# Expert layers: second product in halves, the next gather in two parts, the last pair outside the loop

## Chip, cores and metric

One core of a Trainium2 chip (trn2) runs the kernel; the other cores take no part. The metric is the device time of one execution in microseconds (us).

## What is computed

A generative backbone of two blocks in float32 on 512 tokens of 1024 features (and 256 context tokens). The first block has two attention layers, the second block has a recurrent and convolutional layer and a conformer layer. Behind each of the two layers of the second block comes a mixture of experts, and that is what the change touches:

```
def _ec_moe(h, router, w1, w3, w2):
    bsz, n, _ = h.shape
    cap = EC_CAPACITY * n // N_EXPERTS          # 64
    probs = jax.nn.softmax(jnp.einsum('bnd,de->ben', h, router), axis=1)
    gates, idx = lax.top_k(probs, cap)
    xs = h[bidx, idx]
    a = jnp.einsum('becd,edf->becf', xs, w1)
    g = jnp.einsum('becd,edf->becf', xs, w3)
    y = jnp.einsum('becf,efd->becd', jax.nn.silu(a) * g, w2) * gates[..., None]
    return jnp.zeros_like(h).at[bidx, idx].add(y)
```

There are 16 experts, each takes its 64 best tokens, and w1, w3 and w2 are 1024 x 1024 per expert: 12 MiB of weights an expert, 192 MiB a layer, read once.

## The kernel before

Tokens lie transposed in SBUF: XC is the residual (128 partitions x 8 blocks of features x tokens), HT its normalised form. Engines work on instruction streams of their own and meet at semaphores. The code of each engine is a set of functions in which `me` counts uses of shared buffers (`Count`, with `next_big`, `fills`, `over`, `enter`, `leave`). PSUM has three of them that matter here: two of 128 x 1024 named BIG (use k takes BIG[k % 2]; `big_filled` counts uses that PE filled, `big_free` those that a reader gave back) and PT of 128 x 1024 for transposes (`pt_filled`, `pt_free`).

The expert layer runs over **pairs** of experts, eight a layer (`MOE_PAIRS`), in a hardware loop on PE, ACT, DVE and, with one pair less, SP. With two experts of 64 tokens each a pair fills 128 columns or partitions. For a pair, in PE's order (lines 1200 to 1271, `experts` on PE):

1. W1: `both_experts(..., XS, 0)`, 64 matmuls of 64 columns x 512, the left operand being the gathered tokens XS, the right one streamed from the weights. ACT makes SIL of it (line 1585).
2. Four transposes of the gated one-hot matrix GONEH into PT (line 1234), which DVE copies to GSCAT.
3. W3: the same 64 matmuls. DVE multiplies with SIL into HX (line 2085).
4. `gather()` for the next pair: 64 matmuls of 128 columns x 128, of HTOK (tokens by features) with the one-hot matrix ONEH, into a BIG buffer. ACT copies it to XS (`gathered`, line 1572). The last pair does this too, for a pair that isn't there.
5. Eight transposes of HX into PT (line 1250), which ACT copies to HXT (line 1590).
6. W2 ("second product"): 64 matmuls from HXT into BIG. ACT copies the result to YK (line 1593).
7. Scatter: 16 matmuls of YK blocks with GSCAT (line 1265), two into each of four uses of BIG; DVE adds each, times a modulation, to XC (line 2094).

Matmuls issued through the helper `mm` have line 706 in the profile, and most of the buffers named ARENA are views of one SBUF area.

**Weights.** SP issues all loads in order. A unit is 1 MiB: 256 rows of one weight matrix, split over 128 partitions. A pair has 24 units (8 of W1, 8 of W3, 8 of W2; in each group they alternate between the two experts), and 12 slots form a ring (`MOE_RING`): six in the buffer W, six in ARENA, so six loads each show as "W<-in_exp_w x6" and "ARENA<-in_exp_w x6" (line 596). Each slot has a semaphore `moe_loaded`. PE counts finished units with `unit_done`; the count `unit_used` is raised by the next matmul that PE issues, and SP's load of unit m + 12 waits until unit m is counted:

```
sp.wait_ge(unit_used, i * MOE_UNITS + (base + m - MOE_RING + 1))
load_expert(m % MOE_UNITS, i * 8 + 8 * (m // MOE_UNITS))
```

In `both_experts` PE goes by quarters q of the inner dimension; each quarter takes a unit of either expert and serves all 1024 outputs, and then both units are done:

```
for k in range(2):
    for half in range(2):
        for e in range(2):
            last = mm(out[e * CAP:e * CAP + CAP, half * 512:half * 512 + 512],
                      rows[:, 2 * q + k, e * CAP:e * CAP + CAP],
                      w[e][:, k, half * 512:half * 512 + 512],
                      q == 0 and k == 0, q == 3 and k == 1)
```

Behind the first expert layer comes the conformer layer, the first four units of whose weights take slots that the last pair's W3 units held (line 633); behind the second comes the last norm and the output.

## Time and profile before

| | |
|---|---|
| median of 3 runs | 3248.62 us (3248.2 to 3253.83) |
| the profiled execution | 3254.39 us, its span 3252.6 us |
| TensorE's mean granted clock in it | 0.966 of 2.4 GHz |
| PE matmul, busy | 2936.6 us, 90% |
| DVE, busy | 1225.8 us, 38% |
| ACT, busy | 778.7 us, 24% |
| moved by DMA | 584.21 MB, mean 180 GB/s |
| expert weights, loads | 192 + 192 of 1024 KB |

The profile is of one execution. PE is the matmul engine, PEld its weight load, DVE the vector, ACT the scalar engine, SP the one that issues most loads. Matmuls are pipelined and their ends are modelled, so that a busy PE need not be at its peak. "Idle before" is the time that an engine stood still before an instruction, with what ended it. Times in the timeline are from the span's start.

### The profile page before, as it was taken

The numbers are of one execution on the slowest core, as the hardware profiler recorded it, in microseconds if no ns is written. First come the engines' busy times: TensorE is split into PE (matmuls) and PEld (weight loads), VectorE is DVE, ScalarE is ACT, GpSimd is POOL, SyncE is SP. The second block draws the span as 40 slices with busy tenths as digits, with TensorE's granted clock in tenths as the row PEclk, the third lists the DMA queues.
The fourth block names the chain that finished last, engine by engine and source line by source line (L and its number), as shares of the span: only waits on it lengthen the run. The fifth ranks groups of instructions, "written<-read, shape, count | busy, mean of one in ns | idle before, by whom it ended". The sixth has DMA issues, their size and how long they took to land.

```text
span 3252.6 us, 33869 instructions
## 1 busy us (share of the span) xinstructions
PE 2936.6 (90%) x13400; PEld 1535.2 (47%) x13400; DVE 1225.8 (38%) x2359; ACT 778.7 (24%) x1357; POOL 80.5 (2%) x154
## 2 busy tenths in 40 slices
PE   5999889998999999989898887999998987999998
PEld 2555655654545555554443443444433433444433
DVE  1345564674024465670465543111111533111112
ACT  3223344332022344331352102000002122010011
POOL 0000000000000000010000000000000000000000
PEclk8999999999999999999998888999999988999999
DMA  6122222123113233342111024999996223999996
GB/s 267 51 83 90 70 79 71 65 91 111 65 46 121 95 110 104 105 144 107 43 52 39 0 91 166 409 410 410 410 410 263 78 78 135 409 410 410 410 410 269
DMA packets 139515, 584.21 MB, mean 180 GB/s; under 512 B 10160, under 2 KB 10160, under 8 KB 127248
## 3 DMA queue, kind: packets, MB, share of 16 engines
q1 hardware_dynamic: 118992, 503.60, 39.5%
q0 software_dynamic: 20416, 79.11, 7.3%
q8 instruction: 75, 1.23, 0.2%
q14 instruction: 32, 0.26, 0.0%
HBM read 580.58 MB, written 2.10 MB: 179 GB/s over the span
## 4 chain that ended last, share of the span: by engine, by line
PE 78%; DVE 9%; ACT 6%; DMA 5%; issue 3%; SPq 0%; DVEq 0%; ACTq 0%
PE BIG L706 43%; PE PJ L706 20%; PE BIG L1265 4%; DMA W<-in_exp_w 3%; PE PJ L932 3%; PE PT L911 3%; PE BIG L894 2%; DVE SPILL L1653 2%; PE BIG L898 1%; DMA W<-in_units 1%; ACT ARENA L1400 1%; ACT ARENA L1390 1%; DVE STAT L1792 1%; ACT ARENA L1590 1%; ACT ARENA L1345 0%
## 5 line engine op out<-in xcount | busy, mean ns | idle before, releaser
L706 PE MATMUL PJ<-HT,W 128*128 128x512 f32 (+1 forms) x1792 | 647.2, 515 | 28.2 <-ACT HT L1321 11.3
L706 PE MATMUL BIG<-ARENA 128*64 128x512 f32 (+1 forms) x2688 | 476.1, 459 | 2.5 <-DVE ARENA L2067 2.5
L706 PEld LDWEIGHTS PJ<-HT,W 128*128 128x128 f32 x1792 | 336.1, 192 | 284.4 <-issue 250.5
L706 PE MATMUL BIG<-W,ARENA 128*64 128x512 f32 (+1 forms) x1664 | 371.8, 580 | 39.9 <-ACT ARENA L1590 18.5
L706 PEld LDWEIGHTS BIG<-ARENA 128*64 128x64 f32 (+1 forms) x2688 | 245.9, 162 | 225.2 <-issue 225.2
L706 PE MATMUL BIG<-HT,W 128*128 128x512 f32 (+1 forms) x768 | 330.0, 592 | 14.0 <-ACT HT L1321 5.7
L706 PE MATMUL BIG<-ARENA,W 128*128 128x512 f32 (+1 forms) x832 | 321.0, 548 | 4.9 <-ACT ARENA L1546 4.9
L1400 ACT ACTIVATE ARENA<-PT 128x512 f32<-128x512 f32 (+1 forms) x280 | 150.3, 572 | 471.3 <-PE PT L911 470.0
L706 PEld LDWEIGHTS BIG<-W,ARENA 128*64 128x64 f32 (+1 forms) x1664 | 143.5, 142 | 253.2 <-issue 209.9
L2094 DVE SCALAR_TENSOR_TENSOR XC<-BIG,MOD,XC 128x512 f32<-128x512 f32 x128 | 90.2, 747 | 417.6 <-PE BIG L1265 417.6
L706 PEld LDWEIGHTS BIG<-HT,W 128*128 128x128 f32 x768 | 149.9, 196 | 191.3 <-issue 180.8
L706 PEld LDWEIGHTS BIG<-ARENA,W 128*128 128x128 f32 x832 | 159.4, 192 | 165.2 <-issue 159.2
L1653 DVE CUSTOM_DVE_ANT_0 SPILL<-W,VEC 128x1024 bf16<-128x1024 f32 x164 | 210.0, 1281 | 7.9 <-DMA W<-in_mod_rows 2.4
L1390 ACT ACTIVATE ARENA<-BIG,STAT 128x768 f32<-128x768 f32 (+6 forms) x240 | 174.2, 731 | 56.8 <-DVE STAT L1792 56.2
L1792 DVE TENSOR_REDUCE STAT<-BIG 128x1 f32<-128x768 f32 (+6 forms) x240 | 174.1, 742 | 29.9 <-PE BIG L898 24.9
L911 PE MATMUL PT<-CONST,ARENA 128*128 128x128 f32 x1056 | 157.2, 284 | 17.8 <-ACT ARENA L1400 16.1
L932 PE MATMUL PJ<-ARENA 128*64 128x128 f32 x2112 | 144.2, 279 | 20.8 <-DVE ARENA L1753 5.8
L932 PEld LDWEIGHTS PJ<-ARENA 128*64 128x64 f32 x2112 | 115.2, 137 | 88.7 <-issue 45.5
L911 PEld LDWEIGHTS PT<-CONST,ARENA 128*128 128x128 f32 x1056 | 113.1, 141 | 73.9 <-issue 38.7
L1265 PE MATMUL BIG<-ARENA 128*128 128x512 f32 x256 | 114.5, 600 | 18.7 <-issue 18.7
L1746 DVE TENSOR_SCALAR ARENA<-ARENA,STAT 128x512 f32<-128x512 f32 (+3 forms) x240 | 123.5, 515 | 8.4
L1304 ACT ACTIVATE HT<-XC 128x512 f32<-128x512 f32 (+1 forms) x64 | 42.2, 702 | 299.5 <-DVE XC L1681 288.1
(234 smaller groups left out, 1962.2 us busy)
## 6 DMA issues: line engine op xcount, KB each, us to landing
W<-in_exp_w SPq DMA_DIRECT2D x192, 1024.0 KB, 15.4
ARENA<-in_exp_w SPq DMA_DIRECT2D x192, 1024.0 KB, 17.4
W<-in_units SPq DMA_DIRECT2D x90, 1024.0 KB, 4.9
W<-in_mod_rows POOLq DMA_DIRECT2D x126, 512.0 KB, 3.6
ARENA<-in_bias_b POOLq DMA_DIRECT2D x16, 448.0 KB, 5.0
XC<-in_x SPq DMA_DIRECT2D x1, 3072.0 KB, 25.3
W<-in_mod_vectors POOLq DMA_DIRECT2D x2, 1024.0 KB, 11.2
out_t<-HT SPq DMA_DIRECT2D x8, 256.0 KB, 2.2
```

What stands on the lines that cost most here:

```text
L706: ins = pe.matmul(out, lhsT, rhs, start=start, stop=stop)
L894: pe.matmul(BIG[h][:, N - (b - a) * P:N], Q[rows, i % 2, t * P:t * P + P], keys[rows, a * P:b * P], start=True, stop=True)
L911: last = pe.transpose(PT[:, a:a + P], PROB[:, h, y * P:y * P + P], const("ident"))
L932: last = pe.matmul(PJ[use_o[0]][head * HD:head * HD + HD, 0:P], V[:, buf_of[i], tile, head * HD:head * HD + HD], PTS[:, at:at + P], start= ...
L1265: last = pe.matmul(BIG[k_use % 2][:, half * N:half * N + N], YK[:, m * P:m * P + P], GSCAT[:, :], start=True, stop=True)
L1304: act.activation(HT[:, k, 0:n], XC[:, k, 0:n], ACT.Square).then_inc(squares, 1)
L1390: act.activation(PROB[:, h, 0:b - a], BIG[h][:, a:b], ACT.Exp, bias=STAT[:, c:c + 1], accum_out=STAT[:, 4 + c:5 + c]).then_inc(probs_exp, 1)
L1400: act.activation(PTS[:, a:a + w], PT[:, bank:bank + w], ACT.Copy).then_inc(t_copied, 1)
L1653: dve.tensor_tensor_reduce(SPILL[:, :], MODW[:, row % 2, :], MODV[:, which, :], 1.0, vec("mod_b", at), ALU.mult, ALU.add, MOD[:, at:at + 1 ...
L1746: dve.tensor_scalar(probs, probs, STAT[:, 8 + c:9 + c], None, ALU.mult)\
L1792: dve.tensor_reduce(STAT[:, c:c + 1], out[:, a:b], AX.X, ALU.max, negate=True).then_inc(max_ready, 1)
L2094: ins = dve.scalar_tensor_tensor(XC[:, m, 0:N], BIG[k_use % 2][:, half * N:half * N + N], mod(group, 5, m, 0), XC[:, m, 0:N], ALU.mult, AL ...
```

## The change

Four things, all in the expert layer.

- The second product has its output in two halves (`half_outputs`): all four quarters for columns 0 to 511, then all four again for 512 to 1023. A new semaphore `y_half_filled` tells ACT of the first half, which it copies to YK while PE does the second (`y_half_copied`). W2's units are counted as done in the second half alone.
- The gather for the next pair is cut in two: feature blocks 0 to 3 ahead of the transposes of HX, blocks 4 to 7 behind them. ACT copies HXT first and the gathered tokens afterwards.
- The scatter begins after `y_half_copied`; its fifth product waits for the copy of the second half.
- The loops on PE, ACT and DVE run over seven pairs. The eighth is written out behind them, without a gather, without the next one-hot matrix and without the copy to XS.

```diff
...
@@ -1172,17 +1174,13 @@
                 pe.wait_ge(big_free[(tok_use - 1) % 2], me.over(tok_use - 1))
                 assert not unit["open"] and unit["n"] == ring_base[layer]
-                def gather():
-                    pe.wait_ge(onehot_ready, me.next("onehot_ready"))
-                    k_use = me.next_big()
-                    pe.wait_ge(big_free[k_use % 2], me.over(k_use - 2))
-                    for k in range(KT):
+                def gather(k_use, tiles):
+                    for k in tiles:
                         for t in range(TT):
                             last = mm(BIG[k_use % 2][:, k * P:k * P + P], HTOK[:, t, k * P:k * P + P],
                                       ONEH[:, t, :, :].rearrange("p a b -> p (a b)"), t == 0, t == TT - 1)
-                    last.then_inc(big_filled, 1)
-                    return k_use
+                    return last
                 pe.wait_ge(onehot_ready, me.next("onehot_ready"))
                 halves = []
@@ -1197,8 +1195,32 @@
                     last.then_inc(big_filled, 1)
                     halves.append((k_use % 2, me.over(k_use)))
                 pe.wait_ge(big_free[halves[0][0]], halves[0][1])
-                with pe.Fori(0, MOE_PAIRS) as i:
-                    me.enter(i, dict(PER_PAIR, onehot_ready=1, gates_ready=1))
+                def expert_pair(done, last_pair):
+                    def both_weights(which, q):
+                        w = []
+                        for m in range(8 * which + 2 * q, 8 * which + 2 * q + 2):
+                            rounds = layer * (MOE_ALL // MOE_RING) + (done * MOE_UNITS + m) // MOE_RING + 1
+                            pe.wait_ge(moe_loaded[m % MOE_RING],
+                                       me.value(16 * rounds, 16 * MOE_UNITS // MOE_RING))
+                            w.append(moe_slot(m).rearrange("p (k n) -> p k n", k=2))
+                        return w
+                    def half_outputs(out, half):
+                        for q in range(4):
+                            w = both_weights(2, q)
+                            for k in range(2):
+                                for e in range(2):
+                                    last = mm(out[e * CAP:e * CAP + CAP, half * 512:half * 512 + 512],
+                                              HXT[:, 2 * q + k, e * CAP:e * CAP + CAP],
+                                              w[e][:, k, half * 512:half * 512 + 512],
+                                              q == 0 and k == 0, q == 3 and k == 1)
+                            if half == 1:
+                                unit_done()
+                                unit_done()
+                        return last
                     def both_experts(out, rows, which):
@@ -1206,12 +1228,7 @@
                         for q in range(4):
                             if which == 0 and q == 2:
                                 pe.wait_ge(big_free[halves[1][0]], halves[1][1])
-                            w = []
-                            for m in range(8 * which + 2 * q, 8 * which + 2 * q + 2):
-                                rounds = layer * (MOE_ALL // MOE_RING) + m // MOE_RING + 1
-                                pe.wait_ge(moe_loaded[m % MOE_RING],
-                                           me.value(16 * rounds, 16 * MOE_UNITS // MOE_RING))
-                                w.append(moe_slot(m).rearrange("p (k n) -> p k n", k=2))
+                            w = both_weights(which, q)
                             for k in range(2):
                                 for half in range(2):
                                     for e in range(2):
@@ -1241,7 +1258,11 @@
                     pe.wait_ge(big_free[k_hidden % 2], me.over(k_hidden - 2))
                     both_experts(BIG[k_hidden % 2], XS, 1)
-                    k_next = gather()
+                    if not last_pair:
+                        k_next = me.next_big()
+                        pe.wait_ge(onehot_ready, me.next("onehot_ready"))
+                        pe.wait_ge(big_free[k_next % 2], me.over(k_next - 2))
+                        gather(k_next, range(4))
                     pe.wait_ge(big_free[k_hidden % 2], me.over(k_hidden))
                     m_hid = me.next_pt()
@@ -1249,26 +1270,37 @@
                     for f in range(KT):
                         ins = pe.transpose(PT[:, f * P:f * P + P], HX[:, f * P:f * P + P], const("ident"))
                     ins.then_inc(pt_filled, 1)
-                    pe.wait_ge(big_free[k_next % 2], me.over(k_next))
+                    if not last_pair:
+                        gather(k_next, range(4, KT)).then_inc(big_filled, 1)
                     pe.wait_ge(pt_free, me.pt_over(m_hid))
                     k_use = me.next_big()
                     pe.wait_ge(big_free[k_use % 2], me.over(k_use - 2))
-                    both_experts(BIG[k_use % 2], HXT, 2)
-                    pe.wait_ge(big_free[k_use % 2], me.over(k_use))
+                    half_outputs(BIG[k_use % 2], 0).then_inc(y_half_filled, 1)
+                    half_outputs(BIG[k_use % 2], 1).then_inc(big_filled, 1)
+                    pe.wait_ge(y_half_copied, me.next("y_half_copied"))
+                    y_use = k_use
                     for m2 in range(4):
                         k_use = me.next_big()
                         if k_use >= 2:
                             pe.wait_ge(big_free[k_use % 2], me.over(k_use - 2))
                         for half in range(2):
                             m = 2 * m2 + half
+                            if m == 4:
+                                pe.wait_ge(big_free[y_use % 2], me.over(y_use))
                             last = pe.matmul(BIG[k_use % 2][:, half * N:half * N + N], YK[:, m * P:m * P + P],
                                              GSCAT[:, :], start=True, stop=True)
                             if m == 0:
                                 last.then_inc(unit_used, unit["open"])
                                 unit["open"] = 0
                         last.then_inc(big_filled, 1)
-                    me.leave(MOE_PAIRS)
+                with pe.Fori(0, MOE_PAIRS - 1) as i:
+                    me.enter(i, dict(PER_PAIR, onehot_ready=1, gates_ready=1, y_half_copied=1))
+                    expert_pair(0, False)
+                    me.leave(MOE_PAIRS - 1)
+                expert_pair(MOE_PAIRS - 1, True)
             pe.wait_ge(consts_loaded, 32)
             pe.wait_ge(cvec_ready, me.next("cvec_ready", 2))
@@ -1577,22 +1609,30 @@
                     act.wait_ge(big_filled, me.fills(k_use))
                     act.activation(XS[:, 4 * half:4 * half + 4, :].rearrange("p a b -> p (a b)"),
                                    BIG[k_use % 2][:, 0:512], ACT.Copy).then_inc(big_free[k_use % 2], 1)
-                with act.Fori(0, MOE_PAIRS) as i:
-                    me.enter(i, PER_PAIR)
+                def expert_pair(last_pair):
                     me.pt += 1
                     k_use = me.next_big()
                     act.wait_ge(big_filled, me.fills(k_use))
                     act.activation(SIL, BIG[k_use % 2][:, :], ACT.Silu).then_inc(big_free[k_use % 2], 1)
                     me.big += 1
-                    gathered()
                     m_hid = me.next_pt()
                     act.wait_ge(pt_filled, me.pt_fills(m_hid))
                     act.activation(HXT.rearrange("p a b -> p (a b)"), PT[:, :], ACT.Copy).then_inc(pt_free, 1)
+                    if not last_pair:
+                        gathered()
                     k_use = me.next_big()
+                    act.wait_ge(y_half_filled, me.next("y_half_filled"))
+                    act.activation(YK[:, 0:512], BIG[k_use % 2][:, 0:512], ACT.Copy).then_inc(y_half_copied, 1)
                     act.wait_ge(big_filled, me.fills(k_use))
-                    act.activation(YK, BIG[k_use % 2][:, :], ACT.Copy).then_inc(big_free[k_use % 2], 1)
+                    act.activation(YK[:, 512:1024], BIG[k_use % 2][:, 512:1024], ACT.Copy).then_inc(big_free[k_use % 2], 1)
                     me.big += 4
-                    me.leave(MOE_PAIRS)
+                with act.Fori(0, MOE_PAIRS - 1) as i:
+                    me.enter(i, dict(PER_PAIR, y_half_filled=1))
+                    expert_pair(False)
+                    me.leave(MOE_PAIRS - 1)
+                expert_pair(True)
                 return [me.big - 4 + k // 2 for k in range(KT)]
@@ -2070,20 +2110,22 @@
                 onehots(slice(0, 2))
                 me.big += 2
-                with dve.Fori(0, MOE_PAIRS) as i:
-                    me.enter(i, dict(PER_PAIR, onehot_ready=1))
-                    gate = PROBS[:, :, bass.ds(i * 2, 2)].unsqueeze(3).to_broadcast([P, TT, 2, CAP])
+                def expert_pair(these, following):
+                    gate = PROBS[:, :, these].unsqueeze(3).to_broadcast([P, TT, 2, CAP])
                     dve.tensor_tensor(GONEH, ONEH, gate, ALU.mult).then_inc(gates_ready, 1)
                     m_pt = me.next_pt()
                     dve.wait_ge(pt_filled, me.pt_fills(m_pt))
                     dve.tensor_copy(GSCAT, PT[:, 0:N]).then_inc(pt_free, 1)
-                    onehots(bass.ds(i * 2 + 2, 2))
+                    if following is not None:
+                        onehots(following)
                     k_silu = me.next_big()
                     k_use = me.next_big()
                     dve.wait_ge(big_filled, me.fills(k_use))
                     dve.wait_ge(big_free[k_silu % 2], me.over(k_silu))
                     dve.tensor_tensor(HX, SIL, BIG[k_use % 2][:, :], ALU.mult).then_inc(big_free[k_use % 2], 1)
-                    me.big += 1
+                    if following is not None:
+                        me.big += 1
                     me.pt += 1
                     me.big += 1
                     for m2 in range(4):
@@ -2094,7 +2136,12 @@
                             ins = dve.scalar_tensor_tensor(XC[:, m, 0:N], BIG[k_use % 2][:, half * N:half * N + N],
                                                            mod(group, 5, m, 0), XC[:, m, 0:N], ALU.mult, ALU.add)
                         ins.then_inc(big_free[k_use % 2], 1)
-                    me.leave(MOE_PAIRS)
+                with dve.Fori(0, MOE_PAIRS - 1) as i:
+                    me.enter(i, dict(PER_PAIR, onehot_ready=1))
+                    expert_pair(bass.ds(i * 2, 2), bass.ds(i * 2 + 2, 2))
+                    me.leave(MOE_PAIRS - 1)
+                expert_pair(slice(N_EXPERTS - 2, N_EXPERTS), None)
             dve.memset(ROUTER[:, DEPTH * KT * N_EXPERTS:], 0.0)
             dve.memset(CCS[:, 32:64], 0.0).then_inc(cvec_ready, 1)
```

## Rows read from the trace of the kernel before

**Rows 1.** Page, the span in 40 slices: rate of transfers.

```profile
GB/s 267 51 83 90 70 79 71 65 91 111 65 46 121 95 110 104 105 144 107 43 52 39 0 91 166 409 410 410 410 410 263 78 78 135 409 410 410 410 410 269
```

**Rows 2.** Windows: us, busy times of the engines, granted clock, DMA share, GB/s.

```profile
2090.00:2150.00 60.00, 57.67 (x286) 25.68 (x284) 8.70 (x13) 5.27 (x5) 0.00 (x0) 1.00 1.03 409
...
2390.00:2450.00 60.00, 56.51 (x278) 25.20 (x276) 8.65 (x12) 4.59 (x5) 0.00 (x0) 1.00 1.03 409
```

**Rows 3.** Chain of waits: scatter of pairs 2, 3, 6 and 7.

```profile
2127.10 7.16 PE BIG L1265 x16
...
2187.15 7.16 PE BIG L1265 x16
...
2368.20 7.16 PE BIG L1265 x16
...
2429.64 7.16 PE BIG L1265 x16
```

**Rows 4.** Timeline of the second pair, stage one: start, us, engine, line.

```profile
2102.54 7.41 PE L706 MATMUL BIG<-ARENA 128*128 128x128 f32 x64
2102.75 1.22 DVE L2085 TENSOR_TENSOR ARENA<-ARENA,BIG 128x1024 f32<-128x1024 f32 x1 [12.70 <-PE BIG L706]
...
2109.79 1.04 PE L1250 MATMUL PT<-CONST,ARENA 128*128 128x128 f32 x8
...
2110.91 1.02 ACT L1590 ACTIVATE ARENA<-PT 128x1024 f32<-128x1024 f32 x1
...
2111.98 3.65 PE L706 MATMUL BIG<-W,ARENA 128*64 128x512 f32 x16 [1.16 <-ACT ARENA L1590]
```

**Rows 5.** Timeline of the first pair, stage one, and windows as its transfers start.

```profile
2014.13 10.52 PE L706 MATMUL BIG<-W,ARENA 128*64 128x512 f32 x48
2014.24 0.60 ACT L1578 ACTIVATE ARENA<-BIG 128x512 f32<-128x512 f32 x1 [2.98 <-PE BIG L706]
...
2028.60 1.94 PE L706 MATMUL BIG<-ARENA 128*64 128x512 f32 x8
...
2019.00:2020.00 1.00, 1.00 (x8) 0.34 (x6) 0.00 (x0) 0.00 (x0) 0.00 (x0) 1.00 0.35 29
2020.00:2021.00 1.00, 1.00 (x6) 0.29 (x4) 0.00 (x0) 0.00 (x0) 0.00 (x0) 1.00 0.52 164
2021.00:2022.00 1.00, 1.00 (x8) 0.38 (x6) 0.00 (x0) 0.00 (x0) 0.00 (x0) 1.00 1.00 406
```

**Rows 6.** Timeline of the last pair, stage two, and a window as the transfers end.

```profile
3200.92 3.65 PE L706 MATMUL BIG<-W,ARENA 128*64 128x512 f32 x16 [1.17 <-DMA W<-in_exp_w]
...
3213.95 3.65 PE L706 MATMUL BIG<-W,ARENA 128*64 128x512 f32 x16 [1.16 <-ACT ARENA L1590]
...
3229.07 7.16 PE L1265 MATMUL BIG<-ARENA 128*128 128x512 f32 x16 [1.17 <-issue]
...
3234.55 1.41 DVE L2094 SCALAR_TENSOR_TENSOR XC<-BIG,MOD,XC 128x512 f32<-128x512 f32 x2 [0.36 <-PE BIG L1265]
...
3236.16 2.08 PE L706 MATMUL BIG<-HT,CONST 128*32 128x512 f32 x12
...
3218.00:3220.00 2.00, 2.00 (x12) 0.58 (x9) 0.00 (x0) 0.00 (x0) 0.00 (x0) 1.00 0.74 293
```

**Rows 7.** Windows: stops of PE ahead of the stages, and the clock behind them.

```profile
341.00:343.50 2.50, 0.04 (x1) 0.04 (x1) 1.09 (x3) 2.47 (x5) 0.00 (x0) 1.00 0.00 0
343.60:347.00 3.40, 3.40 (x17) 3.40 (x18) 1.02 (x1) 2.30 (x3) 0.00 (x0) 0.50 0.02 5
1130.40:1133.00 2.60, 0.00 (x0) 0.00 (x0) 1.27 (x3) 2.57 (x5) 0.00 (x0) 1.00 0.00 0
1133.20:1140.00 6.80, 6.80 (x62) 6.80 (x63) 1.02 (x1) 2.92 (x4) 0.00 (x0) 1.00 0.00 0
2627.60:2631.20 3.60, 0.00 (x0) 0.00 (x0) 3.38 (x7) 0.00 (x0) 0.00 (x0) 0.91 1.03 421
2631.30:2641.00 9.70, 8.03 (x18) 1.92 (x18) 4.88 (x8) 4.84 (x9) 0.00 (x0) 0.51 0.04 15
```

More of the change, by code:

```diff
@@ L495, in build @@
         filt_summed = sem("filt_summed")
+        y_half_filled = sem("y_half_filled")
+        y_half_copied = sem("y_half_copied")
         half_copied = sem("half_copied")
```

## Prediction

> **What bounds the kernel now.** I read the page's slices of transfer rate first: 409 to 410 GB/s stand through both expert stages, and nowhere else for as long [rows 1]. Then the table of busy time by windows: in an early and in a late stretch of an expert stage the queues have a share of 1.03 and move 409 GB/s, while PE is busy 57.67 and 56.51 of 60 us [rows 2]. Both look full, so the question is which one sets the pace. The chain of waits tells it by the distance between first scatter products of successive pairs: 2187.15 - 2127.10 = 60.05 us early, 2429.64 - 2368.20 = 61.44 us late [rows 3]. A pair's weights are 24 units of 1,048,576 bytes, 25.17 MB, and at 410 GB/s they take 61.4 us (2.557 us a unit). So PE's own pair takes 60.05 us, the weights' 61.4 us. PE starts each stage with 12 units in hand, eats into them at 1.35 us a pair, and waits for weights from the sixth pair on. The transfers never pause between the first released unit and the last one. The end of a stage is therefore: start of the stream + 180 units (192 less the 12 in hand) + what PE does after the last unit lands.
>
> **PE's pair, part by part.** The timelines of a pair show two gaps that the change aims at. The second product starts 1.16 us after the transposes (1.04 us), as ACT copies the gathered tokens first and HXT only then [rows 4]. With the gather in two parts ACT copies HXT (1.02 us) while PE does the second part, half of 7.41 us: this gap goes. The 1.17 us between second product and scatter, idle time in the scatter's row [rows 6], is the copy of YK, as large as that of HXT. With the first half copied in the shadow of the second product's other half (7.0 us), the scatter's first two products need nothing new. Its third waits, through the alternation of the two BIG buffers, for the copy of the second half: 0.60 us for 512 columns [rows 5], under two products at 7.16/16 = 0.45 us: nothing, or 0.1. The transposes still wait for DVE's product (1.22 us), now under the first part of the gather (3.7 us). The second product keeps its 64 matmuls and their 13.95 us (3229.07 - 1.17 - 3213.95), 0.218 us each; only their order changes. PE's pair becomes 60.05 - 1.16 - 1.17 = 57.7 us. That saving of 2.3 us times 16 pairs, and the 7.41 us of the unused gather in each stage's last pair, 52 us in all, I cost at **nothing**: the weights' 61.4 us a pair cover them. In the first pair its last unit is there 3 us before PE wants it (the 12th of the stream is announced at 2020.5 + 30.7 + 1.9 = 2053.1, half 0 wants it 24 products after 2050.8, at 2056.0, both starts worked out below); PE gains 3.65 us on the weights per pair, so it waits from the second pair on, and for 3.65 us a pair.
>
> **What the new order asks of the ring.** The second product now reads its eight units twice, so the first two are given back only after half 0 (32 matmuls) and a quarter of half 1 (8, and 1 more that carries the release): 41 x 0.218 = 8.9 us after its start, against 3.7 us before. First pair of stage one [rows 5]: W1 starts at 2014.13, its first release is 17 products later, at 2017.9, and the transfers grow over 29 and 164 to 406 GB/s in the us after 2019, 2020 and 2021, which I count as a start at full rate at 2020.5, 2.6 us after the release. The 16 units released by W1 and W3 feed the queues until 2020.5 + 16 x 2.557 = 2061.4. The second product would start at 2028.60 + 13.9 (W3) + 3.7 + 1.0 + 3.7 = 2050.8; its first release comes at 2059.7, its data 2.6 us later, at 2062.3. So the queues stand still for **0.9 us** once a stage (bounds 0 and 1.5). **Later pairs.** When the last W2 unit is announced, four units are still under way. By the last pair of stage two, a unit is announced 1.9 us after its data: the wait for W3's last unit ends at 3200.92, eight units are 20.46 us, and the transfers end at 3218 + 0.74 x 2 = 3219.5 [rows 6]. The queues are thus fed until 10.2 - 1.9 = 8.3 us after the announcement; the first release is due after 17 products (3.7 us), its data at 6.3 us. 2.0 us are to spare, so nothing here at full clock. Loads of SP, otherwise, stay in their order; those of the conformer behind stage one need slots of W3, which are released no later.
>
> **The tail after the last unit.** Before: announced at 3219.5 + 1.9 = 3221.4, the next stage's first product at 3236.16 [rows 6]: 14.8 us, since PE reaches the last two units only at 3213.95 + 10.5 = 3224.4. After: half 0 can't end before them, and all of half 1 stands behind them: 1.75 (8 products) + 6.98 (half 1) + 7.16 (scatter) = 15.9 us. That is **+1.1 us** a stage (bounds 0.5 and 1.6). The shorter last pair of PE doesn't help: it only reaches the wait sooner. This waiting unit is also why the 7.41 us of gather bring nothing.
>
> **TensorE's clock.** In the new last pair PE stands still twice for about 3 us, before the third and the fourth quarter of half 0 (units arrive every 5.1 us, a quarter takes 1.75), and in pairs before once for up to 3.65 us. The trace shows what follows such a stop elsewhere [rows 7]: after 2.5 us without a matmul (341.0 to 343.5) the granted clock is 0.50 up to 347; after 3.6 us (2627.6 to 2631.2) with a shorter stop behind it, 0.51 up to 2641; but after 2.6 us (1130.4 to 1133.0) it stayed 1.00. Half of 2.4 GHz doubles what products take. In the last pair what stands behind the last unit on PE alone is 8.7 us at full clock; if the low level holds for 3.4 us of it (343.6 to 347) to 5.8 (what is left up to 2641 of the fall after 2631.3, once the shorter stop is over), 1.7 to 2.9 us are added. The scatter is safe, as DVE sets its pace (1.41 us busy and 0.36 idle from one pair of updates to the next [rows 6], against 0.9 us for two products at full clock). I take **+2.2 us** a stage, bounds 0 and 4. In the other pairs 3.4 us of low clock cost PE 1.7 us of the 3.65 to spare: nothing, and the first release at 5.4 + 2.6 = 8.0 us still beats 8.3.
>
> The Trainium skill (TensorE: Matmul & The Clock Gate, "HAM oscillation — how this bites in real kernels") says that a kernel whose matmuls stop for a DMA in every tile starts every tile at the low clock. By that rule every pair is hit, not just the last, and the time would be that of the second rival below; by the row with 1130.4 none need be. Here the trace agrees for two of the three stops in [rows 7].
>
> **Sum.** Two stages x (0.9 + 1.1 + 2.2) = +8.4 us. The profiled execution took 3254.39 us around its span of 3252.6; it is 5.8 us over the median of the runs, 3248.62, and the difference is applied to the median: **3257.0**, +0.26%. About 0.2% (6.5 us) is what a measurement of this kernel can tell from no change.
>
> **Rivals.** (1) *The clock holds*, as after 1133.0 in [rows 7]. Then 2 x 2.0 = +4.0 us: 3252.6, no difference to be told. Two successive stops speak against it. (2) *The queues run dry in every pair*. It decides if the low clock lasts over about 3.7 us after each wait for W2's last unit: with all 17 products at half speed the release comes after 7.4 us, its data at 10.0 us against 8.3. 1.7 us a pair in 12 pairs (two stages, the second to the seventh) are 20 us; with the forecast's sum that gives 3277. Against it speaks that the lost PE time shortens the wait that causes it, and that most falls are short. (3) *Faster*: the stream isn't the bound but follows PE's releases, so that it speeds up with PE. Then PE's 2.3 us times 16 and the two gathers come in full: 3248.6 - 52 = 3197. The point from which it decides is a rate of 25.17 MB in 57.7 us, 436 GB/s; against it speaks the flat 409 GB/s in early pairs, where PE never waits [rows 2]. (4) *No copy or transposition is in fact covered*, as the order on ACT would hold it back: PE's pair stays at 60 us, still under 61.4; the sum is that of the forecast.
>
> **How the numbers follow.** Forecast, with the fourth rival, 0.52; of it 0.08 falls under 6.5 us. Clock holds 0.30. Dry in every pair 0.13. Faster 0.05. Slower by over 0.2%: 0.44 + 0.13 = 0.57; within: 0.38; faster: 0.05. The forecast's own bounds are 2 x (0.5) = +1 and 2 x (1.5 + 1.6 + 4) = +14; the range takes the clock rival in, and part of the second: 3250 to 3266.
>
> **What the changed profile would show.** Right: distances between first scatter products of 61.4 us from the second or third pair on; PE waiting for W2 units in half 0 and no more for W3; no gap between second product and scatter; a dip of the transfer rate near 2061 and no other; a granted clock under 1 around the end of each stage's last pair; 16 to 19 us from the last announcement to the next stage's product. Wrong: distances under 61 us past the third pair (third rival), over 62 us (second), or the clock 1.00 in the last pair (first).

## The result, and the profile after

The changed kernel takes 3258.6 us (median of 17 runs, 3253.43 to 3262.98) against 3252.92 (median of 17, 3248.2 to 3257.43). The ratio of the paired measurement is 1.0015, interval 1.0008 to 1.0022: **+4.9 us, 2.6 to 7.2**. The forecast was +8.4 us, 0.26%; the sign was right and the time lies in the stated range, but the size was too high, and the case with the largest chance, slower by over 0.2%, isn't what came: +0.15% lies within it. The profiled execution has a span of 3261.1 us against 3252.6; it is the longest of the 17, 4.4 us over their median, so the profile shows more of the loss than most executions have.

The page's slices of transfer rate and the shares of its chain by line:

```profile
GB/s 266 54 87 82 70 89 61 67 90 110 65 46 116 100 107 107 104 144 107 43 52 39 0 90 173 406 410 410 410 410 254 77 77 151 406 410 410 410 410 250
...
PE BIG L708 39%; PE PJ L708 20%; DMA ARENA<-in_exp_w 8%; PE BIG L1292 3%; PE PJ L934 3%; PE PT L913 3%; PE BIG L896 2%; DVE SPILL L1693 1%; PE BIG L900 1%; ACT ARENA L1432 1%; DMA W<-in_units 1%; ACT ARENA L1422 1%; DVE STAT L1832 1%; SPq L598 0%; ACT ARENA L1377 0%
```

Both expert stages still stand at 410 GB/s, as in [rows 1], and the chain now runs through "DMA ARENA<-in_exp_w" for 8% of the span: PE waits for weights in nearly every pair. The chain of waits shows each pair of stage one (start, us, what):

```profile
2068.50 7.12 PE BIG L1292 x16
...
2099.62 18.84 DMA ARENA<-in_exp_w
...
2118.60 8.80 PE BIG L708 x40
2127.40 7.12 PE BIG L1292 x16
...
2161.06 18.84 DMA ARENA<-in_exp_w
...
2180.04 10.50 PE BIG L708 x40
2190.54 7.12 PE BIG L1292 x16
...
2250.28 7.12 PE BIG L1292 x16
...
2313.42 7.12 PE BIG L1292 x16
```

The first products of the scatter are 58.9 us apart once, then 63.14 and 59.74 us in turn: 61.44 on average, exactly the 61.44 of the late pairs in [rows 3]. All of PE's shorter pair has become a wait for W2's last units. PE's waits in stage two, by what ended them (total us, times, longest):

```profile
PE BIG L708 <- DMA ARENA<-in_exp_w: 20.8, 9, 3.2
...
PE PT L1271 <- DVE ARENA L2126: 1.3, 1, 1.3
```

In the seven pairs of the loop the two gaps of [rows 4, 6] are gone, as forecast. In the last pair, which has no gather to cover them, PE still waits 1.3 us for DVE ahead of the transposes (the row above) and 1.16 us behind them. The timeline of the first pair (its last row is cut by the window):

```profile
2046.33 3.84 PE L708 MATMUL BIG<-ARENA 128*128 128x128 f32 x32
...
2050.88 3.74 PE L708 MATMUL BIG<-ARENA 128*128 128x128 f32 x32
2051.08 1.02 ACT L1621 ACTIVATE ARENA<-PT 128x1024 f32<-128x1024 f32 x1 [18.08 <-PE PT L1271]
...
2054.54 1.94 PE L708 MATMUL BIG<-W,ARENA 128*64 128x512 f32 x8
...
2061.68 0.60 ACT L1626 ACTIVATE ARENA<-BIG 128x512 f32<-128x512 f32 x1 [6.00 <-PE BIG L708]
...
2068.43 1.98 PE L1292 MATMUL BIG<-ARENA 128*128 128x512 f32 x4
```

HXT is copied (L1621) under the second part of the gather, W2 follows the gather without idle time, the first half of the output is copied (L1626) under the second half's products, and the scatter has no idle time before it. From scatter to scatter that pair would take 57.6 us, as an experiment below shows. But W1 began at 2017.97 and the first release of a W2 unit is due 41 products after 2054.54, at 2063.5. Windows of 1 us show what the queues do then (last three columns: granted clock, DMA share, GB/s):

```profile
2064.00:2065.00 1.00, 1.00 (x8) 0.39 (x6) 0.00 (x0) 0.00 (x0) 0.00 (x0) 1.00 1.03 414
2065.00:2066.00 1.00, 1.00 (x8) 0.33 (x6) 0.00 (x0) 0.00 (x0) 0.00 (x0) 1.00 1.08 197
2066.00:2067.00 1.00, 1.00 (x6) 0.29 (x4) 0.00 (x0) 0.00 (x0) 0.00 (x0) 1.00 0.85 295
2067.00:2068.00 1.00, 1.00 (x8) 0.29 (x4) 0.00 (x0) 0.00 (x0) 0.00 (x0) 1.00 0.89 348
```

The transfers dip from 2065 to 2068; what is missing to 410 GB/s is 0.9 us' worth. No later pair has a dip. The last pair of stage two, against [rows 6]:

```profile
3220.83 3.11 PE L708 MATMUL BIG<-ARENA 128*64 128x512 f32 x8 [3.18 <-DMA ARENA<-in_exp_w]
3225.89 3.68 PE L708 MATMUL BIG<-ARENA 128*64 128x512 f32 x8 [1.96 <-DMA ARENA<-in_exp_w]
3229.33 3.08 PE L708 MATMUL BIG<-W,ARENA 128*64 128x512 f32 x8
3232.23 5.33 PE L708 MATMUL BIG<-ARENA 128*64 128x512 f32 x24
3237.49 7.19 PE L1292 MATMUL BIG<-ARENA 128*128 128x512 f32 x16
3244.61 2.08 PE L708 MATMUL BIG<-HT,CONST 128*32 128x512 f32 x12
```

And two windows of it (granted clock, DMA share and GB/s are the last three columns):

```profile
3221.50:3225.80 4.30, 2.44 (x6) 0.30 (x2) 0.00 (x0) 0.00 (x0) 0.00 (x0) 0.50 0.63 251
3225.90:3231.50 5.60, 5.60 (x14) 1.91 (x16) 0.00 (x0) 0.60 (x1) 0.00 (x0) 0.50 0.00 0
```

PE gets the last two units at 3225.89 (idle 1.96 in the row, ended by the DMA) and the next stage begins at 3244.61, 18.72 us later, instead of 14.8. Forty products of the second product stand behind the last unit; the granted clock is 0.50 while they begin, and 8 products take 3.44 us where they take 1.7 to 1.75 at full clock.

I measure a **stage** from W1's first product in its first pair to the first product of the norm behind the last pair, as it leaves out what happens elsewhere. Before, 2498.16 - 2014.13 = 484.03 and 3236.16 - 2752.23 = 483.93 us; after, 487.33 and 488.50. What lies ahead of stage one has the same code in all kernels here, and yet stage one began between 2010.97 and 2018.0 us in their profiles. A profile's span alone therefore says little of a change of 5 us; stages do.

### The profile page after: what moved, and what is told of

It is laid out like the page before. It is cut to its first block, busy times and chain, and to the rows that moved or that the text cites. A ratio compares the mean times of both kernels' runs of the same rounds, so it can differ in the third digit from the quotient of the medians.

```text
span 3261.1 us, 33663 instructions
## 1 busy us (share of the span) xinstructions
PE 2943.6 (90%) x13272; PEld 1531.8 (47%) x13272; DVE 1224.9 (38%) x2357; ACT 778.4 (24%) x1369; POOL 80.5 (2%) x154
## 4 chain that ended last, share of the span: by engine, by line
PE 74%; DMA 10%; DVE 8%; ACT 6%; issue 1%; SPq 0%; DVEq 0%; ACTq 0%
PE BIG L708 39%; PE PJ L708 20%; DMA ARENA<-in_exp_w 8%; PE BIG L1292 3%; PE PJ L934 3%; PE PT L913 3%; PE BIG L896 2%; DVE SPILL L1693 1%; PE BIG L900 1%; ACT ARENA L1432 1%; DMA W<-in_units 1%; ACT ARENA L1422 1%; DVE STAT L1832 1%; SPq L598 0%; ACT ARENA L1377 0%
## 5 line engine op out<-in xcount | busy, mean ns | idle before, releaser
L708 PE MATMUL BIG<-ARENA 128*64 128x512 f32 (+1 forms) x2560 | 484.3, 481 | 44.0 <-DMA ARENA<-in_exp_w 41.5
L708 PEld LDWEIGHTS BIG<-ARENA 128*64 128x64 f32 (+1 forms) x2560 | 238.0, 163 | 272.9 <-issue 272.9
L913 PE MATMUL PT<-CONST,ARENA 128*128 128x128 f32 x1056 | 159.1, 287 | 17.5 <-ACT ARENA L1432 15.9
L934 PE MATMUL PJ<-ARENA 128*64 128x128 f32 x2112 | 146.1, 282 | 22.4 <-DVE ARENA L1793 7.4
```

The source lines that it names most:

```text
L708: ins = pe.matmul(out, lhsT, rhs, start=start, stop=stop)
L913: last = pe.transpose(PT[:, a:a + P], PROB[:, h, y * P:y * P + P], const("ident"))
L934: last = pe.matmul(PJ[use_o[0]][head * HD:head * HD + HD, 0:P], V[:, buf_of[i], tile, head * HD:head * HD + HD], PTS[:, at:at + P], start= ...
```

## Experiments

All eleven kernels were timed and profiled. Stages are in us, one and two; "last unit" is the time from W1's first product to the product whose wait for the last two W2 units ended, "behind it" the rest of the stage.

| kernel | ratio to the kernel before, interval | stages | last unit | behind it |
|---|---|---|---|---|
| before | 1 | 484.03, 483.93 | no wait | |
| after | 1.0015, 1.0008 to 1.0022 | 487.33, 488.50 | 469.98, 469.78 | 17.35, 18.72 |
| after_again | 1.0012, 1.0004 to 1.0021 | 487.36, 485.84 | 470.10, 469.99 | 17.26, 15.85 |
| light_before | 0.9969, 0.9956 to 0.9983 | 480.36, 480.35 | no wait | |
| light_after | 0.9841, 0.9825 to 0.9857 | 457.95, 457.62 | no wait | |
| halves_only | 1.0005, 0.9996 to 1.0014 | 485.88, 485.87 | 470.03, 470.02 | 15.85, 15.85 |
| early_only | 0.9988, 0.9980 to 0.9997 | 482.87, 482.93 | no wait | |
| last_out_only | 0.9984, 0.9975 to 0.9993 | 481.22, 481.21 | 469.32, 469.31 | 11.90, 11.90 |
| whole_product | 0.9990, 0.9981 to 0.9999 | 481.31, 481.17 | 469.41, 469.27 | 11.90, 11.90 |
| early_copy | 0.9970, 0.9958 to 0.9982 | 480.02, 480.13 | 469.31, 469.43 | 10.71, 10.70 |
| early_copy_again | 0.9975, 0.9966 to 0.9984 | 480.02, 480.00 | 469.32, 469.30 | 10.70, 10.70 |
| filled_stops | 1.0033, 1.0020 to 1.0046 | 490.12, 490.09 | no wait | |
| filled_short | 1.0006, 0.9997 to 1.0015 | 486.10, 485.98 | 470.25, 470.13 | 15.85, 15.85 |

**Is the stream the bound, and is PE's saving real?** Two kernels load half of each unit, columns 0 to 511, and compute both halves of the output from it; columns 512 to 1023 of the weights are never read. The number and size of the products stay:

```diff
-sp.dma_start(moe_slot(m).rearrange("p (k n) -> p k n", k=2), ...
+sp.dma_start(moe_slot(m).rearrange("p (k n) -> p k n", k=2)[:, :, 0:512], ...
-          w[e][:, k, half * 512:half * 512 + 512],
+          w[e][:, k, 0:512],
```

> The kernel before, with half of each unit of expert weights loaded (columns 0 to 511 of each block) and both output halves computed from it; the products keep their number and size. Theory (the weights' stream sets the pace, 61.4 us a pair, and PE's own pair is 60.05): the stream falls to 30.7 us a pair, all pairs take PE's 60.05, a stage from W1's first product to the next stage's first takes 480.4 us instead of 484.0, together -7.2 us or -0.22%. Rival (PE sets the pace in both kernels): no change, 484.0.

> The changed kernel with the same halved loads. Theory: PE's pair of 57.7 us shows at last, and the gather that the last pair lacks too: a stage of 50.5 + 7 x 57.7 - 7.4 + 1.3 (transposes wait for DVE) + 1.2 + 7.1 = 456.6 us, against 484.0 before: -54.8 us, -1.7%. Rival (the new order saves PE nothing, since the copies are held up on ACT): as light_before, -0.2%.

Measured: 480.36 us a stage (480.4 expected) and 457.95 and 457.62 (456.6 expected). The first scatter products of light_after are 57.61 us apart in all pairs but the last (57.7 expected). The 1.0 and 1.35 us over the expected stage lie in the last pair: behind the waits of 1.32 and 1.16 us around its eight transposes the granted clock is 0.53 (2449.6 to 2452.6 in stage one), and the first 8 products take 3.2 and 3.1 us instead of 1.75. A window of light_after:

```profile
2100.00:2160.00 60.00, 60.00 (x305) 27.85 (x304) 9.97 (x13) 5.55 (x6) 0.00 (x0) 1.00 0.68 223
```

PE is busy for 60.00 of 60 us and the queues for 0.68 of the time: the picture of a kernel bound by PE, which neither of the two whole kernels shows.

With the weights out of the way the change is worth 22.4 and 22.7 us a stage, and 1.3% of the kernel. With them it costs 1.9 to 4.6 us a stage (after and after_again). So the rival in which PE sets the pace falls, and also the one in which the copies stay uncovered.

**Which part costs?** One part of the change at a time, each taken to the kernel before. halves_only:

```diff
-both_experts(BIG[k_use % 2], HXT, 2)
-pe.wait_ge(big_free[k_use % 2], me.over(k_use))
+half_outputs(BIG[k_use % 2], 0).then_inc(y_half_filled, 1)
+half_outputs(BIG[k_use % 2], 1).then_inc(big_filled, 1)
+pe.wait_ge(y_half_copied, me.next("y_half_copied"))
```

> The kernel before with the halved second product and its two copies alone: the gather stays whole and ahead of the transposes, all eight pairs stay in the loop, gather of the last one included. Theory: the second product of the first pair begins 1.1 us later than in the changed kernel, so the queues stand dry for 1.9 to 2.1 us instead of 0.8; behind the last unit 15.9 us; one stop of 2.2 us in the last pair, with 0 to 1.7 us of clock. A stage of 487.0 to 489, +6 to +10 us, +0.2 to +0.3% against before. Rival (the written-out pair or the parted gather carries the loss): as the kernel before.

Measured: 485.88 and 485.87, +1.9 us a stage where +3 to +5 were expected; the timed ratio, 1.0005, can't be told from 1. Behind the last unit come the expected 15.85 us, at full clock. Its dip is as deep as expected, in windows of 1 us:

```profile
2059.00:2060.00 1.00, 1.00 (x8) 0.37 (x6) 0.00 (x0) 0.00 (x0) 0.00 (x0) 1.00 0.89 352
2060.00:2061.00 1.00, 1.00 (x8) 0.35 (x6) 0.00 (x0) 0.00 (x0) 0.00 (x0) 1.00 0.17 70
2061.00:2062.00 1.00, 1.00 (x6) 0.29 (x4) 0.00 (x0) 0.00 (x0) 0.00 (x0) 1.00 0.85 98
2062.00:2063.00 1.00, 1.00 (x8) 0.36 (x6) 0.00 (x0) 0.00 (x0) 0.00 (x0) 1.00 0.86 332
```

What is missing to 410 GB/s there is 1.9 us' worth, twice that of the changed kernel. But the last unit comes at 470.03, only 0.7 us later than in the kernels without a dip (469.3). Where the other 1.2 us went is seen at the end of the stream, first in the kernel before and then in halves_only:

```profile
3219.00:3220.00 1.00, 1.00 (x6) 0.29 (x4) 0.00 (x0) 0.00 (x0) 0.00 (x0) 1.00 0.45 176
3220.00:3221.00 1.00, 1.00 (x8) 0.42 (x6) 0.00 (x0) 0.00 (x0) 0.00 (x0) 1.00 0.08 33
```

```profile
3218.00:3219.00 1.00, 0.76 (x4) 0.00 (x0) 0.00 (x0) 0.00 (x0) 0.00 (x0) 1.00 1.06 422
3219.00:3220.00 1.00, 0.00 (x0) 0.00 (x0) 0.00 (x0) 0.00 (x0) 0.00 (x0) 1.00 0.84 332
3220.00:3221.00 1.00, 0.17 (x2) 0.20 (x4) 0.00 (x0) 0.00 (x0) 0.00 (x0) 1.00 0.01 4
```

In the kernel before most of the queues are done by 3219.5 and some of the 16 DMA engines go on (shares 0.45 and 0.08); in halves_only nearly all end together (0.84, then 0.01). PE waits for 16 landings of each unit, and the traces keep the time of every one. In the kernels without a dip the last of the 16 comes 1.35 to 1.65 us behind the median one, from some 15 to 20 us into the stage to its end; it falls behind right after a packet of 16 KB in the queue that the profile names q8 instruction, which takes 1.0 to 1.1 us. Behind the dip the distance is 0.65 to 0.8 us in the changed kernel and 0.3 us in halves_only. So the pause let the part that was behind catch up, and a dip costs less than its length. I had read 1.9 us between data and announcement from the mean of the engines; part of it was this tail.

last_out_only has the last pair behind the loop, with no gather in it, and is else as before:

```diff
-with pe.Fori(0, MOE_PAIRS) as i:
+with pe.Fori(0, MOE_PAIRS - 1) as i:
...
+expert_pair(MOE_PAIRS - 1, True)
```

> The kernel before with its last pair written out behind the loop, without gather; the gather of the other pairs whole and ahead of the transposes, the second product and its copy whole. Theory: PE stands in time before the last units, behind them come 16 products, copy and scatter, 11.9 us instead of 14.8: a stage of 481.3 us, as with the parted gather beside it, -5.4 us in all, -0.17%. The parted gather is then worth nothing. Rival (the parted gather carries the gain of the kernel with whole product): a stage of 484.

Measured: 481.22 and 481.21, ratio 0.9984. Without the gather's 7.4 us PE is waiting when the last units come, and 11.9 us stand behind them instead of 14.8. The changed kernel has nothing of this gain: its halved product needs the last units 24 products (5.2 us) earlier than the whole one, so that PE waits for them with the gather too (halves_only, 2.08 us), and 15.85 us stand behind them either way.

whole_product is the changed kernel but for this:

```diff
-half_outputs(BIG[k_use % 2], 0).then_inc(y_half_filled, 1)
-half_outputs(BIG[k_use % 2], 1).then_inc(big_filled, 1)
-pe.wait_ge(y_half_copied, me.next("y_half_copied"))
+both_experts(BIG[k_use % 2], HXT, 2)
+pe.wait_ge(big_free[k_use % 2], me.over(k_use))
```

> The changed kernel with the whole second product of the kernel before and its one copy of 1024 columns; the two-part gather and the last pair outside the loop stay. Theory: behind the last unit stand 16 products (3.5 us), the copy (1.2) and the scatter (7.2), 11.9 us against 14.8 before: -2.9 us a stage, -6 us, -0.18%, and no dip of the transfers in the first pair. Rival (the gather's parts or the written-out pair cost time): over 0% against the kernel before.

Measured: 481.31 and 481.17, the same as last_out_only. The parted gather, the only difference of the two, is worth nothing in either direction, though it shortens PE's pair. Undoing the halves gives 6.0 and 7.3 us a stage back to the changed kernel (6.1 and 4.7 against after_again), and no dip and no low clock behind the last unit are left.

**Early copy without the late release.** The last quarter alone goes by halves:

```diff
-half_outputs(BIG[k_use % 2], 0).then_inc(y_half_filled, 1)
-half_outputs(BIG[k_use % 2], 1).then_inc(big_filled, 1)
+quarters_outputs(BIG[k_use % 2]).then_inc(big_filled, 1)
...
+order = [(k, half) for k in range(2) for half in range(2)]
+if q == 3:
+    order = [(k, half) for half in range(2) for k in range(2)]
+for k, half in order:
...
+    if q == 3 and (k, half) == (1, 0):
+        last.then_inc(y_half_filled, 1)
+unit_done()
+unit_done()
```

> The changed kernel, but the second product goes by quarters for all 1024 outputs as before, and only in its last quarter by halves, so that the first half of the copy still runs ahead. Theory (what is lost is the half product behind the last unit, the dry queues of the first pair and the clock after the stops): behind the last unit stand 16 products (3.5 us), scatter 7.2, together 10.8 us against 14.8 before and 15.9 and the clock after; units are released as early as before; stops of about 1.6 us, clock 1.00. -4.0 us a stage, -8 us, -0.25% against the kernel before. Rival (the loss lies elsewhere, in the code outside the loop or the two-part gather): as slow as the changed kernel, +0.15%.

> The kernel with quarters for all outputs and the last quarter by halves once more, unchanged, for a second interval and profile. Theory: a stage of 480.1 us again, ratio to the kernel before 0.9975 (-8 us) within 0.001. Rival: the first measurement of 0.9970 was helped by what differs ahead of the stages, and the ratio comes nearer to 1.

> The kernel before, but the second product's last quarter goes by halves and the first half is copied while the second is computed; gather whole, last pair in the loop. Theory: in the last pair PE reaches the last units 3 us after they are announced, so only the copy's gap of 1.17 us goes: a stage of 482.9 us, -1.1, together -2 us, -0.07%. The rest of what the kernel with quarters and the other two edits gained (-4.0 a stage) then needs the last pair's PE work to be shorter too. Rival (the early copy alone makes that gain): 480 us a stage, -0.25%.

Measured: 480.02 to 480.13 us a stage in two profiles, ratios 0.9970 and 0.9975: this version beats the kernel before by 8 to 10 us, and the changed one by more. Its last pair of stage two (the last row is cut by the window):

```profile
3206.65 3.65 PE L708 MATMUL BIG<-ARENA 128*64 128x512 f32 x16 [1.05 <-DMA ARENA<-in_exp_w]
3211.70 3.65 PE L708 MATMUL BIG<-ARENA 128*64 128x512 f32 x16 [1.40 <-DMA ARENA<-in_exp_w]
3215.28 7.19 PE L1295 MATMUL BIG<-ARENA 128*128 128x512 f32 x16
3222.40 1.65 PE L708 MATMUL BIG<-HT,CONST 128*32 128x512 f32 x10
```

Behind the last unit (idle 1.40 before 3211.70, ended by the DMA) stand 16 products and the scatter, 10.7 us. The same order in the kernel before (early_only; gather whole, last pair in the loop) gives 482.87 and 482.93, the 1.1 us expected of the copy's gap alone: without the shorter last pair PE is late for the last units.

**The clock.** The changed kernel a second time, and then with its stops filled:

> The changed kernel once more, unchanged, to see what differs from execution to execution. Theory: the dip of the first pair and the wait at the last unit are the same to 0.1 us, while the clock's share behind the last unit moves between 0 and 4 us, so that a stage lies between 485.9 and 489.9. Rival: a stage of 487.3 and 488.5 again, the clock's share being fixed by the kernel.

Measured: 487.36 and 485.84. Stage two's last pair in this execution, with the granted clock of two windows of it behind (the last row is cut by the window):

```profile
3218.41 3.30 PE L708 MATMUL BIG<-ARENA 128*64 128x512 f32 x8 [3.18 <-DMA ARENA<-in_exp_w]
3223.48 1.94 PE L708 MATMUL BIG<-ARENA 128*64 128x512 f32 x8 [1.78 <-DMA ARENA<-in_exp_w]
...
3232.22 7.19 PE L1292 MATMUL BIG<-ARENA 128*128 128x512 f32 x16
3239.33 1.07 PE L708 MATMUL BIG<-HT,CONST 128*32 128x512 f32 x8
```

```profile
3218.90:3222.10 3.20, 2.81 (x8) 0.58 (x4) 0.00 (x0) 0.00 (x0) 0.00 (x0) 0.50 0.83 330
3222.50:3224.00 1.50, 0.52 (x4) 0.29 (x6) 0.00 (x0) 0.00 (x0) 0.00 (x0) 1.00 0.01 5
```

The same stop of 3.18 us as in the first profile is followed by a low clock, but here it is over at 3222.25, before the last unit at 3223.48, and the 8 products ahead of it had slack. Behind the last unit come 15.85 us, as in halves_only and filled_short. So the clock cost 1.5, 2.9, 1.4 and 0 us in the four stages seen. The stops are longer than in halves_only (3.18 against 2.08 us) because the last pair lacks the gather: halves_only keeps it, its clock holds through both stages, and its stages (485.9) are shorter than three of the changed kernel's four.

In half_outputs of filled_stops (filled_short has range(3)):

```diff
+if last_pair and half == 0 and q >= 2:
+    for _ in range(6):
+        pe.matmul(PT[:, 0:512], const("ident"), HTOK[:, 0, 0:512], start=True, stop=True)
```

> The changed kernel, and in the last pair of each stage six products of 128 columns x 512 into the unused PT ahead of the third and the fourth quarter of half 0, where PE would stand still for the weights; their result isn't read. Theory (the clock falls for those stops and slows what stands behind the last unit by 1.5 to 2.8 us): the granted clock stays 1.00 to the end of the stage, behind the last unit come 15.9 us, and a stage takes 485.9 us, that is +1.9 against before (484.0) instead of +3.3 and +4.6; against before +0.12%. Rival (the clock doesn't matter, the written-out pair costs the time by itself): a stage of 487 to 488.5 us.

> The changed kernel with three instead of six products of 512 columns into the unused PT ahead of the third and of the fourth quarter of half 0 in the last pair: 2.7 us each, where the six took 5.4 and made PE itself late. Theory: no stop over 1 us, clock 1.00 to the end of the stage, 15.9 us behind the last unit, a stage of 485.8 us against 487.4, 488.5 and 485.8 seen of the changed kernel. Rival (the clock doesn't matter): up to 488.5 with the clock at 1.00.

filled_stops missed: 490.1 us a stage. Each filler product shows as two instructions of 0.45 us, so six took 5.4 us where the stop is 3.2, and PE came late to the last unit. It says nothing of the clock. With three, the timeline of the last pair in stage two:

```profile
3214.47 2.84 PE L1215 MATMUL PT<-ARENA,CONST 128*128 128x512 f32 x6
3217.73 1.94 PE L708 MATMUL BIG<-ARENA 128*64 128x512 f32 x8 [0.41 <-DMA ARENA<-in_exp_w]
3219.59 2.84 PE L1215 MATMUL PT<-ARENA,CONST 128*128 128x512 f32 x6
3222.81 1.94 PE L708 MATMUL BIG<-ARENA 128*64 128x512 f32 x8 [0.37 <-DMA ARENA<-in_exp_w]
...
3231.54 7.19 PE L1295 MATMUL BIG<-ARENA 128*128 128x512 f32 x16
```

The stops are 0.4 us, nothing in the last pair runs slow, behind the last unit stand 15.85 us and the stages are 486.10 and 485.98. This is the changed kernel less its clock: +2.1 us a stage against before, of which 1.05 stand behind the last unit and the rest, 0.8 to 0.95, is the last unit's later arrival.

## Why the prediction was right or wrong

- **The bound.** Right: 61.44 us a pair on average, and 0 for a saving of 52 us. Without the stream's bound most of that saving is there: light_after is 22.4 and 22.7 us a stage below light_before, 45 us of the 52. The rest stays in the last pair, with its waits of 1.32 and 1.16 us around the transposes and about 1.4 us of low clock behind them.
- **PE's pair.** 57.7 us forecast, 57.61 measured. Both gaps went in the seven pairs of the loop, and the extra wait of the third scatter product cost nothing. That the last pair keeps the first gap, and waits for DVE besides, the forecast didn't say; under the stream's bound it cost nothing.
- **The dip.** Its place (2061.4 to 2062.3 forecast for a start at 2014.13, so 2065.2 to 2066.1 for one at 2017.97) and length (0.9 us) were right. Its price was mis-sized: the last unit came 0.5 to 0.8 us later (0.7 on average), not 0.9. halves_only shows with the longer dip that the part that lagged catches up: 1.9 us, of which 0.7 remained. In the changed kernel the dip may have cost nothing at all: the last wait of pair seven ends 407.8 to 408.0 us into the stage, which is one pair (61.44) ahead of the 469.3 of the kernels without a dip, and the delay shows in the last pair alone. There the lag of the last landing grows from 0.65 to 0.8 back to 1.3 to 1.5 us, with further instruction packets near the start of the written-out pair (one of 16 KB at 2447 to 2449 in stage one, at 3188 to 3189.5 in stage two). halves_only, with all pairs in the loop, has no instruction packet there and no such delay (61.43 us from the wait in pair seven to the last one); last_out_only has the packet and no delay, but its last landing lags by 1.4 to 1.5 us anyway. That these packets are the cause is not shown by an experiment. In the later pairs no dip was expected or seen.
- **The tail.** 15.9 forecast, 15.85 measured at full clock; +1.05 us a stage.
- **The clock.** Of what the runs explain of the miss, this term is the larger part (1.5 us of 2.0). I took +2.2 us a stage as if the low clock always lay on what stands behind the last unit. In four stages it was 1.5, 2.9, 1.4 and 0: 1.45 on average. The bounds, 0 and 4, hold them all. filled_short, in which the stops are filled, has none of it.
- **The sum.** With what was measured, 2 x (0.7 + 1.05 + 1.45) = +6.4 us, against 4.9 (2.6 to 7.2) timed. The remaining 1.5 us are within the interval; whether unprofiled executions meet the low clock less often wasn't tried.
- **In the other pairs** I expected one distance of 61.4. It was 63.14 and 59.74 in turn in stage one (62.82 and 60.06 in stage two): a stop of 3.17 us, a low clock that makes PE later (10.50 us instead of 8.80 for 40 products in the chain above), so that the next stop is 1.91 us (2.23 in stage two) and the clock holds. A window of the first low stretch:

```profile
2180.10:2183.40 3.30, 3.30 (x10) 1.31 (x12) 0.00 (x0) 0.00 (x0) 0.00 (x0) 0.54 1.03 411
```

The Trainium skill (TensorE: Matmul & The Clock Gate, "HAM oscillation — how this bites in real kernels") has every tile start at the low clock where matmuls stop for a DMA in each. The trace agrees only in part: in the loop it was every second pair, and it cost nothing, since it only shortened the next wait. The rival with dry queues in every pair fell as well: it needed a low clock of over 3.7 us, and the first 16 products behind the stop took 5.15 us (2180.04 to 2185.19) instead of 3.5, so that the units were released in time and the queues stayed at 410 GB/s. The rival of a clock that holds throughout gives the right time for one stage in four, though the clock fell there too.

The chances were set from the sum of +8.4, with its terms near their upper half; with 6 us the same cases would have given "within 0.2%" the larger share. The measurement was finer than the 0.2% that the prediction took as its limit: its interval is 0.07% to either side.

## What to carry to other kernels

Where a stream of weights is the bound, what counts is when the last unit comes and how much work stands behind it; PE's time elsewhere is free, and less of it can even cost: the shorter last pair made PE's stops longer, and a low clock followed them. Passing twice over streamed operands (by output halves) holds every slot longer and puts half of the product behind the last unit. To hide a copy, split only the last part of the product: here that turned +5 us into -8. The removal of unused work in the last iteration pays when it lets PE reach the last unit before it lands (2.7 to 2.9 us a stage, with the split and without it).

## What the hardware showed that I hadn't expected

- The 16 landings of a unit don't come together: in the kernels without a dip the last is 1.35 to 1.65 us behind the median one through nearly the whole stage, and a pause of 1.9 us early in the stage costs only 0.7 at its end. The lag begins next to an instruction packet of 16 KB: in most stages it is 14 to 15 us behind W1's first product, and in those where it comes at 18.5 us the lag begins later too. That the one causes the other is read from their times alone. In halves_only, where they do end together at about 3219.9, the product that waits starts at 3220.83, about 1 us later.
- After stops of 3.17 to 3.19 us the granted clock fell each time in the two profiles of the changed kernel, and after stops of 1.9 to 2.2 us it never did in the middle of a stage; in halves_only, with one stop of 2.1 us in nearly every pair, it stayed at 1.00 through both stages. The length of one stop doesn't decide it alone: in the last pair of light_after two stops of 1.32 and 1.16 us, with eight transposes between them, were followed by a low clock in both stages, and in last_out_only and whole_product in stage one only. The clock that follows a stop of PE is thus felt or not by where the next needed unit happens to land.
